# A two-layer diffusion trunk on one core: a plain first pair of products, norm steps spread over rows, and a one-step evacuation of gated rows

**Profile.** One profiled execution on the slowest core, in us unless ns is written; L12 is line 12 of the kernel. 1 busy time (PEld: TensorE's weight loads), 2 busy tenths in 40 slices (PEclk: granted clock), 3 DMA queues, 4 the chain that ended last, 5 costly groups with the idle time before them and its releaser, 6 DMA issues. The chain is left out here.

```text
span 2891.1 us, 35791 instructions
## 1 busy us (share of the span) xinstructions
PE 2619.4 (91%) x13356; PEld 2317.4 (80%) x13356; DVE 1660.6 (57%) x2446; ACT 1086.0 (38%) x1730; POOL 434.7 (15%) x245
## 2 busy tenths in 40 slices
PE   5798999995999999897977899997799999999887
PEld 2486788675999999875656799976699999977666
DVE  3235777766766666446454333357666666634565
ACT  4423677554332333233443311135433233323332
POOL 1060687431000000002022000023000000000220
PEclk7899999997999999999988799998899999999999
DMA  9911000121322222444643311121222222154543
GB/s 332 316 35 57 7 1 1 64 83 44 91 69 68 68 68 72 148 166 156 212 140 142 113 44 65 58 88 66 60 77 82 68 68 68 54 194 150 196 148 136
DMA packets 209222, 294.44 MB, mean 102 GB/s; under 512 B 11513, under 2 KB 146661, under 8 KB 209119
## 3 DMA queue, kind: packets, MB, share of 16 engines
q1 hardware_dynamic: 205892, 284.62, 30.4%
q0 software_dynamic: 2736, 8.01, 0.7%
q10 hardware_dynamic: 491, 0.42, 0.0%
HBM read 247.73 MB, written 45.29 MB: 101 GB/s over the span
## 5 line engine op out<-in xcount | busy, mean ns | idle before, releaser
L2769 PE MATMUL ps<-d_ring,hs 128*128 128x512 f32 x2376 | 588.0, 408 | 76.8 <-DVE hs L1639 62.9
L2769 PEld LDWEIGHTS ps<-d_ring,hs 128*128 128x128 f32 x2376 | 462.0, 196 | 201.9 <-DVE hs L1639 70.8
L1639 DVE TENSOR_TENSOR d_ring<-d_raw,d_ring 128x1024 fp32r<-128x1024 f32 x132 | 173.0, 1310 | 296.8 <-ACT hs L1002 295.9
L2628 PE MATMUL ps<-act_a,w_A 128*128 128x384 f32 x1584 | 286.5, 340 | 13.6 <-ACT fp L1002 8.3
L2628 PE MATMUL ps<-act_b,w_A 128*128 128x384 f32 x1584 | 285.2, 339 | 13.5 <-ACT fp L1002 8.1
L2628 PEld LDWEIGHTS ps<-act_a,w_A 128*128 128x128 f32 x1584 | 279.4, 191 | 14.5 <-ACT fp L1002 8.8
L2628 PEld LDWEIGHTS ps<-act_b,w_A 128*128 128x128 f32 x1584 | 278.1, 190 | 14.3 <-ACT fp L1002 8.7
L981 POOL TENSOR_TENSOR ey<-ey,gb_end 128x1024 f32<-128x1024 f32 x15 | 35.7, 2381 | 1584.6 <-ACT ey L1458 1584.6
L2416 PEld LDWEIGHTS ps<-act_b,uw 128*128 128x128 f32 x1440 | 253.2, 191 | 2.4 <-issue 2.4
L2416 PE MATMUL ps<-act_b,uw 128*128 128x384 f32 x1440 | 254.6, 340 | 0.3 <-PE ps L2769 0.3
L1002 ACT ACTIVATE d_ring<-d_raw 128x1024 fp32r<-128x1024 f32 x132 | 139.5, 1057 | 266.5 <-PE ps L2769 184.4
(11 more groups left out here) (262 smaller groups left out, 4323.7 us busy)
## 6 DMA issues: line engine op xcount, KB each, us to landing
d_raw<-in_w_down SPq DMA_DIRECT2D x132, 512.0 KB, 3.4
ada_w<-in_w_ada SPq DMA_DIRECT2D x52, 512.0 KB, 6.5
h_rows<-fh SPq DMA_DIRECT2D x44, 576.0 KB, 3.6
h_raw<-h_rows SPq DMA_DIRECT2D x132, 192.0 KB, 3.9
raw_u<-in_w_up SPq DMA_DIRECT2D x44, 512.0 KB, 5.4
raw_odd<-in_w_up SPq DMA_DIRECT2D x44, 512.0 KB, 5.5
end_w<-in_w_ada SPq DMA_DIRECT2D x24, 512.0 KB, 5.7
late_w<-in_w_ada SPq DMA_DIRECT2D x20, 512.0 KB, 6.8
```

Source lines behind the costliest of these rows:

```text
L1639: return v.tensor_tensor(dst, src, hi.bitcast(F32), ALU.subtract)
L2628: mm = pe.matmul(o, w[:, a, k, :], m, start=first and (k, a, i) == (0, 0, 0), stop=last and (k, a, i) == (KH - 1, 1, 0), skip_group_check= ...
L2769: mm = pe.matmul(out, h[:, a, tile % 3 * P:(tile % 3 + 1) * P], d[:, w, 512 * half:512 * half + 512], start=f == 0 and (a, w) == (0, 0), s ...
```

**Starting point.**

| What | us |
|---|---|
| time, median of 3 runs (2891.76 to 2892.74) | 2892.37 |
| profiled execution: its time / its span | 2892.87 / 2891.1 |
| TensorE busy / VectorE busy / ScalarE busy | 2619.4 / 1660.6 / 1086.0 |
| TensorE, down projection (L2769), waited for VectorE's split of h (hs), 17 times | 62.9 |
| the same, waited for VectorE's gated rows (ey), 8 times | 12.5 |
| the first of the hs waits of each layer, at the start of the down projection | 5.91 and 4.83 |
| TensorE, up projection (L2628), waited for turned operands (t), once in each layer | 24.7 |
| the same, for ScalarE's evacuation (fp), 4 times | 16.4 |
| the same, for token operands (act_a, act_b), 4 times | 26.4 |

**Computes.**

```python
x = layer_norm(ALPHA * x + g1 * (m @ w_out[l]), ln_g[l, 0], ln_b[l, 0])
u = layer_norm(x) * (1 + sc2) + sh2
f = conv_ffn(u, w_up[l], ffn_conv_w[l], ffn_conv_b[l], w_down[l])
x = layer_norm(ALPHA * x + g2 * f, ln_g[l, 1], ln_b[l, 1])

def conv_ffn(u, w_up, cw, cb, w_down):
    a, g = jnp.split(u @ w_up, 2, axis=-1)
    return (jax.nn.silu(depthwise_conv(a, cw, cb)) * g) @ w_down
```

**Patch.** The first block of each feed-forward multiplies all three token chunks plainly (eight products in place of seven for the first two chunks), with the four raw weight operands and no sums; its evacuation on VectorE is a convolution over the whole line and three multiplications (`first`, `first_rest`). The sums of tokens are made in one place, after the norm steps that end chunk two, and one of the four (T1) is written over chunk two of the token operand once the plain products have read it. In the down projection `run_down` interleaves the last up block with the first three splits (`last`). The evacuation of a round's three tiles stands behind one row (j == 1) and takes PSUM times gate into an own tile, which frees the banks; the addition of x follows from there. Mean, square root, inverse, scaling and modulation of the three tiles are put at rows of their own (`norm`), two or three rows apart, in place of whole norm steps in consecutive rows. The transposes, the two adaLN blocks beside the rounds, and the loads for them move with it.

```diff
 ORDER = ("A11", "A12", "A22", "S2", "S3", "S1", "S4", "A21")
-ORDER0 = ("A11", "A12", "S3", "S1", "S2", "A22", "S4", "A21")
+FIRST = ("A11", "A12", "A21", "A22")
...
-END_SPOTS = {39: 0, 60: 1}
+END_SPOTS = {NF + 7: 0, 2 * NF + 7: 1}
+END_FROM, END_GAP = 2, 3
+END_TURNS = {r * NF + END_FROM + END_GAP * k + 7: 3 * (r - 1) + k for r in (1, 2) for k in range(3)}
...
+        ln_v = [at(f"lnv{l}", [P, 2, D], F32, o + 46144) for l, o in enumerate(other)]
+        e_t = [at(f"et{i}", [P, D], F32, off_uw + 8192 + 4096 * i) for i in range(2)]
...
+        w_first = dict(zip(FIRST, (w_ops[0][x] for x in ("A11", "A12", "S1", "S3"))))
...
+        def token_tile(l, tile):
+
+            return ln_u[:, tile, :] if tile < 6 else ln_v[l][:, tile % 2, :]
 
         def t_source(x):
-            return (ln_u[:, 3:6, 0:HW], ln_u[:, 3:6, HW:D], ln_u[:, 0:3, HW:D])[x]
+
+            return (ln_u[:, 3:6, 0:HW], ln_u[:, 3:6, HW:D], ln_u[:, 0:3, HW:D], ln_u[:, 0:3, 0:HW])[x]
+
+        def t_dest(l, dest, x, a):
+
+            if x < 3:
+                return t_ops[l][x][:, a, :, :]
+            return dest[:, 0:KH, a, CH:2 * CH].rearrange("p k (s t) -> p s k t", t=P)
+
+        def t_blocks(x):
+            return t_source(x) if x < 3 else t_source(x).rearrange("p s (k t) -> p s k t", t=P)
...
-                    sp.wait_ge(t_lo, 3 * (l + 1))
+                    sp.wait_ge(t_lo, 4 * l + 2)
...
-                        if i in (NF + 18, 2 * NF + 15):
+                        if i in (2 * NF - 1, 3 * NF - 1):
...
-                if i == 30:
+                if i == NF + 2:
                     for a in range(4):
                         end_unit(a)
-                elif i == 44:
+                elif i == NF + 14:
                     for a in range(4, 8):
                         end_unit(a)
                     end_rows_store(0)
...
+                    for x in FIRST:
+                        copy(w_first[x][:, 0, :, :], operand(x, 0)).then_inc(w_hi, 2)
...
+                    if s == NT:
+                        act.wait_ge(p_a, n + 2)
+                        act.wait_ge(pads, 2 * l + 1)
+                        self.line(0, B_A, p1_rdy)
                         self.turned(0)
                         self.turned(1)
-                        act.wait_ge(out_evac, NT * (l + 1))
-                        self.hi(0, 0, "S2")
-                        self.hi(0, 0, "A22")
-                    elif s == NT:
+                    elif s == NT + 1:
+                        act.wait_ge(p_d, n + 2)
+                        self.line(1, B_D, a_ev)
                         self.turned(2)
-                        self.first_product(0, 0)
-                        act.wait_ge(t_lo, 3 * (l + 1))
-                        self.hi(0, 0, "S4")
-                        self.hi(0, 0, "A21")
-                    elif s == NT + 1:
-                        self.first(0, 0)
                         act.wait_ge(act_rdy, NT * (2 * l + 2))
                         for slot in range(3):
                             act.wait_ge(x_st[slot], 48 * (l + 1))
-                        for x in ORDER[:6]:
+                        self.hi(0, 1, "A11")
+                        self.hi(0, 1, "A12")
+                        self.third(0, 0)
+                        self.turned(3)
+                        act.wait_ge(t_lo, 4 * l + 4)
+                        self.hi(0, 1, "A22")
+                        self.silu(0, 0)
+                        for x in ("S2", "S3", "S1", "S4"):
                             self.hi(0, 1, x)
-                        self.third(0, 0)
-                        self.hi(0, 1, "S4")
-                        self.silu(0, 0)
-
...
+                def norm(self, t0, j):
+
+                    for k in range(3):
+                        s = j - END_FROM - END_GAP * k
+                        if s == 1:
+                            self.root1(t0 + k)
+                        elif s == 3:
+                            self.scale1(t0 + k)
+                        if self.l == 0:
+                            if s == 6:
+                                self.root2(t0 + k)
+                            elif s == 8:
+                                self.scale2(t0 + k)
+                            elif s == 11:
+                                self.modulate(t0 + k)
+
...
                     sl = slice(tile * P, (tile + 1) * P)
-                    if 3 <= tile < 6:
-                        before, here = ln_u[:, tile - 3, :], ln_u[:, tile, :]
-                        v.wait_ge(mod_done, tile + (NT * i4 + 1))
-                        v.tensor_tensor(before[:, 0:HW], here[:, 0:HW], before[:, 0:HW], ALU.subtract).then_inc(t_sum, 1)
-                        v.tensor_tensor(here[:, 0:HW], here[:, HW:D], here[:, 0:HW], ALU.subtract)
-                        v.wait_ge(act_hi, tile + (NT * i4 + 1))
-                        v.wait_ge(t_sum, 4 * l + tile - 2)
-                        lo(dest[:, KH:KD, 1, sl], halves(here[:, HW:D]), dest[:, KH:KD, 0, sl])
-                        lo(dest[:, 0:KH, 1, sl], halves(before[:, 0:HW]), dest[:, 0:KH, 0, sl]).then_inc(act_rdy, 1)
-                        chain(v.tensor_tensor(here[:, HW:D], here[:, HW:D], before[:, 0:HW], ALU.subtract))
-                        o = v.tensor_tensor(before[:, HW:D], before[:, HW:D], here[:, HW:D], ALU.subtract)
-                        if tile == 5:
-                            o.then_inc(t_sum, 1)
-                        return
                     v.wait_ge(act_hi, tile + (NT * i4 + 1))
-                    lo(dest[:, :, 1, sl].rearrange("p (a k) t -> p a k t", a=2), token_tile(tile).rearrange("p a (k t) -> p a k t", t=P),
-                       dest[:, :, 0, sl].rearrange("p (a k) t -> p a k t", a=2)).then_inc(act_rdy, 1)
+                    lo(dest[:, :, 1, sl], halves(token_tile(l, tile)), dest[:, :, 0, sl]).then_inc(act_rdy, 1)
...
+                def token_sums(self):
+                    t3, t2, t4, t1 = (t_source(x) for x in range(4))
+                    chain(v.tensor_tensor(t1, t3, t1, ALU.subtract))
+                    chain(v.tensor_tensor(t3, t2, t3, ALU.subtract))
+                    chain(v.tensor_tensor(t2, t2, t1, ALU.subtract))
+                    v.tensor_tensor(t4, t4, t2, ALU.subtract).then_inc(t_sum, 1)
...
+                def first(self):
+
+                    l, n = self.l, NF * self.l + 1
+                    v.wait_ge(a_ev, n)
+                    v.wait_ge(a2_ev, n)
+                    conv3(f_t[l], f_a[l], lambda j: fgrp[:, j, 0:1], conv_done)
+
+                def first_rest(self):
+                    l, n = self.l, NF * self.l + 1
+                    v.wait_ge(silu_done, n)
+                    if l:
+                        v.wait_ge(h_st[0], 16 * NG * l)
+                    for c, (bank, ready, count) in enumerate(((B_B, p_b, n), (B_E, p_e, 2 * n), (B_H, p_h, n))):
+                        v.wait_ge(ready, count)
+                        for s0, ln, p0 in PIECES[c]:
+                            o = v.tensor_tensor(f_h[l][0][:, s0:s0 + ln], f_t[l][:, p0:p0 + ln], ps[:, bank, s0 - c * CH:s0 - c * CH + ln], ALU.mult)
+                        if c < 2:
+                            o.then_inc(summed, (1, len(SUMS) - 1)[c])
+                    o.then_inc(h_mul, 1)
+
                 def behind(self, s):
 
                     if s == NT - 1:
+                        self.token_sums()
+                    elif s == NT:
                         self.turned(0)
                         self.turned(1)
-                        self.late_sums()
-                        self.lo(0, 0, "S2")
-                        self.lo(0, 0, "A22")
-                    elif s == NT:
+                        self.taps(0)
+                    elif s == NT + 1:
                         self.turned(2)
-                        self.second(0, 0)
-                        self.third(0, 0)
-                        self.gate2(0, 0)
-                        self.lo(0, 0, "S4")
-                        self.lo(0, 0, "A21")
-                    elif s == NT + 1:
-                        self.taps(0)
-                        self.line(0, 0)
-                        for x in ORDER[:3]:
+                        self.lo(0, 1, "A11")
+                        self.lo(0, 1, "A12")
+                        self.turned(3)
+                        self.lo(0, 1, "A22")
+                        self.first()
+                        self.sums(0, 1)
+                        self.lo(0, 1, "S2")
+                        self.first_rest()
+                        for x in ("S3", "S1", "S4"):
                             self.lo(0, 1, x)
-                        self.sums(0, 1)
-                        for x in ORDER[3:6]:
-                            self.lo(0, 1, x)
-                        self.conv(0, 0)
-                        self.lo(0, 1, "S4")
-                        self.rest(0, 0)
-
-                def block(self, g, b, last=False):
+
+                def block(self, g, b):
                     if b == 0:
```

(193 more changed lines are left out.)

148 lines of the change are left out of this document (61 added, 87 removed).

**Predicted.** The prediction took TensorE to bound both changed places, idle there for want of data from VectorE and ScalarE. Its sum: 2892.4 - 40 (first pair) - 67 (rounds) - 5 (earlier splits) = about 2780 us, range 2745 to 2835.

**Outcome.**

| | before | after |
|---|---|---|
| median of the runs taken together, us | 2892.07 (2889.19 to 2892.74) | 2761.70 (2759.11 to 2770.43) |
| span of the profiled execution, us | 2891.1 | 2757.3 |
| TensorE busy, us | 2619.4 | 2582.6 |
| TensorE waited for split h (hs) in the down projection, us | 62.9 | 16.3 |
| TensorE waited for gated rows there, us | 12.5 | 0 |

A forecast was written before the change was run, and what follows sets the result against it.

The forecast's parts named there:

- the rounds: Down projection, second and third row rounds of both layers: about 89 us lost, three quarters (67 us) recovered by spreading norm steps.
- The three evacuations in a row: Down projection rounds: three evacuations in a row were still to cost a short wait; no separate size given.
- the waiting between VectorE and ScalarE: Down projection rounds: VectorE, only about half busy, waits in turn on ScalarE inside each norm step.
- The first pair: Up projection, first product to last token chunk: 39 us idle or at lower clock, about half recovered, 20 us a layer.
- the way to a slower kernel: Second pair's operand work queues on VectorE and stalls TensorE, evacuation burst starves every round: about 2905 us; chance of slower 0.04.
- the start of the down projection: Start of the down projection: earlier splits were to give about 5 us.

**Why the prediction was right, and where it was wrong.**

**The direction and the size held.** Forecast were 2780 us (2745 to 2835); the change takes 2761.7 us in place of 2892.1, ratio 0.9556 (0.9534 to 0.9579). The gain is 130 us and not 112: the rounds of the down projection gave 25 us more than forecast and its start did not give the 5 us, so two misses cancel in part.

**The main cause is the spread of the norm steps.** With these steps alone put back, the kernel took 2833.1 us: 71 of the 130 us were gone. A whole step in one row makes VectorE and ScalarE wait for each other (mean, root, inverse, scaling, and only then the next row's high part). Such a row took 9.9 us before, against 4.2 us that TensorE needs, and three or four in a row emptied the buffers. Either remedy breaks it: with the halves of the first norm divided but the tiles in consecutive rows the kernel took 2763.0 us, with whole steps three rows apart 2777.2 us.

**The step that was mis-sized: the rounds.** The prediction put the loss of four rounds at 89 us from the pace of an unbroken stretch and expected three quarters of it back, 67 us. The loss was about right, the share was not: 92.2 us came back, layer 1's rounds now run as 396 matmuls without a gap (92.26 us), and layer 0's take 97.3 us. The three evacuations in a row, for which a short wait was kept back, cost no wait at all: they stand where TensorE still ends its round. Moved to their old place they made the four rounds 10.6 us longer, and the kernel took 2775.9 us.

**What the account left out: GpSimd.** The prediction named only the waiting between VectorE and ScalarE. Within the row of 9.9 us, VectorE's two splits (the low parts of a row of w_down and of h) took 5.0 us in place of 1.8 while GpSimd scaled and shifted the tile that had just been normalised. With the norm steps put back and that scaling done on one column only, the row fell to 6.65 us and the kernel from 2833.1 to 2791.2 us: 38 of the 68 us by which the four rounds had grown again went with GpSimd's work. The slow splits alone cost nothing: with the halves divided and the tiles in consecutive rows they took 2.7 to 3.1 us, and TensorE did not wait. In layer 1 the waiting alone costs nearly nothing either: its two rounds take 185.9 us with whole steps and GpSimd's work cut, 184.8 in the changed kernel, and 204.9 with whole steps and slow splits together. In layer 0, where the second norms stand in the rounds too, 28.8 us stay without the slow splits; by the trace ScalarE waits there for a transpose (4.01 us) and for the second norm's mean (2.79 us), which no run tried by itself.

**The first pair came out at the size forecast, in part by luck.** Of the time between the first product and the last token chunk that was idle or at the lower clock, half was expected back, 20 us a layer, at the price of one more product. By the timelines it is 20.6 us in layer 0 and 21.2 in layer 1, but in three parts. The stretch itself became 22.4 and 21.8 us shorter. The norm stage ahead of it, of which the prediction said nothing, became 4.8 us shorter in each layer; there VectorE no longer makes sums between the tiles. The second block became 6.7 and 5.4 us longer; it now waits for weights (3.1 us) and a product's sum (1.6 us) from VectorE, a stall that the prediction named only as the way to a slower kernel. The waits for turned operands, 24.7 us before, are gone. No run undid this part alone; its share is read from the two traces.

**The step that failed: the start of the down projection.** Earlier splits were to give 5 us. The first rounds became 6.6 us longer, and the ends of the up projection, where the splits no longer stand in the way, 4.4 us shorter: 2.2 us were lost. The splits of the first rows were ready in time before, too; TensorE waits for row 3, whose load is issued behind the store of the last row of h. TensorE now reaches the start 2.1 us earlier, and the split of row 2 was put ahead of the multiplication that ends this h, which comes 1.5 us later. So h is ready 4.9 us behind the start of the down projection and not 1.2 us, and the wait of layer 0 grew from 5.91 to 8.31 us. No run moved these splits back; this is read from the traces.

**One part of the change gave nothing.** With the gated rows leaving PSUM in two steps again, at the new place, the kernel took 2761.0 us. The bank waits (12.5 us before) went because of the place. A rest of the 92.2 us in the rounds stays open: putting back the norm steps makes the four rounds 68.1 us longer and putting back the place 10.6 us by the traces, and no run shows where the other 13.5 us come from. The two put back together were not run.

**What to carry to other kernels.**

When several in-order engines feed a matmul through buffers a few rows deep, put the two halves of a handshake (a statistic on one engine, its root on the other) into different rows, so that each finds the other's answer ready: here that kept TensorE busy even with the tiles in consecutive rows (2763.0 us against 2761.7). Read the period of a row on the feeding engines, not their busy share: they were about half busy while they set the pace. Before moving work ahead of the last stage's end, look for what stands in the DMA queue behind that end.

**What the runs showed of the hardware.**

A VectorE operation with both inputs in SBUF is stretched while GpSimd works on SBUF: the split of 1.23 us took 2.14 to 3.33 us and the one of 0.55 us up to 2.76 us, and with GpSimd's operations cut to one column both were back at 1.23 and 0.55 us. In the trace of the kernel before, a GpSimd operation ends at 1330.19 + 2.36 = 1332.55 us, and the split of w_down that began at 1331.49 ends at 1333.63, a good microsecond behind it; the split of h, begun at 1333.56, ends at 1336.25, 0.42 us behind the end of GpSimd's second operation (1335.83). Each ends about its own usual length behind GpSimd's operation. The Trainium skill, page "SBUF — State Buffer", section "Who interferes with whom", states that "A DVE instruction with two SBUF inputs contends with a GpSimd instruction that reads SBUF", and section "SBUF: two separate sides" that the one that comes second waits for the whole of the other; by that rule, the trace agrees (5.0 us for a pair of splits beside GpSimd, 1.8 us alone).
